# State products of two retention heads computed after the output projection

### What is the reference?

```
k_decay = jnp.exp((L - 1.0 - idx)[:, None] * log_gamma[None, :])
s_new = s * jnp.exp(L * log_gamma)[None, :, None, None] + jnp.einsum(
    'blhd,blhv->bhdv', k * k_decay[None, :, :, None], v)
...
x = x + gt1 * (merged @ lw['w_out'])
h2 = rms_norm(x, lw['norm2_g']) * (1.0 + sc2) + sh2
x = x + gt2 * hierarchical_moe(h2, ...)
return x, ret_state_new, k_rows, v_rows
```

### What does the change do?

The state products of heads 1 and 2 (`LATER`) no longer run in phase R. Once the operands of such a head are split, SyncE stores the four parts (keys high and low, values high and low, 3 MB for a head) in an unused part of the scratch `yg`; ScalarE and VectorE wait for these stores before they overwrite the buffers for the next head. In phase D the parts are loaded again into memory that the output projection has finished with (`load_later`), and TensorE computes the 48 products there (`late_state`), in the places of the five `stay_busy` calls that stand between the output projection and the experts. ScalarE takes the states out and issues their stores (`take_states`). Weight pieces whose buffers overlap the parts wait for the products.

```diff
@@ -54,6 +54,9 @@
 NEG = -1e30
 
 
+LATER = (1, 2)
+
+
 T_DEC, T_SMP, T_KDEC, T_KROW, T_QDEC = 0, 512, 640, 644, 646
 T_RET = 774
 
@@ -93,6 +96,12 @@
     pe.matmul(out, s_hi, m_hi, start=start, stop=False)
     pe.matmul(out, s_hi, m_lo, start=False, stop=False)
     return pe.matmul(out, s_lo, m_hi, start=False, stop=stop)
+
+
+def later_home(io, i):
+
+    rows = io["yg"][4 * P + 6 * P * i:4 * P + 6 * P * (i + 1)]
+    return rows.rearrange("(p a) c -> p (a c)", p=P).rearrange("p (t c) -> p t c", t=NP_T)
 
 
 def rows_of(w, c0):
@@ -186,7 +195,8 @@
         banks += [(f"V{h}", five), (f"G{h}", five), (f"AV{h}", four)]
         jobs += [("C", h, j) for j in (4, 0)] + unit() + [("C", h, j) for j in (1, 2, 3)]
         jobs += [("U", h, u) for u in range(8)]
-        jobs += [("S", h, 0), ("S", h, 1)]
+        if h not in LATER:
+            jobs += [("S", h, 0), ("S", h, 1)]
     pieces += ["GR1", "DQ0", "DK0"]
     banks += [("GR1", five), ("DQ0", five)]
     return Order(pieces, banks, jobs)
...
@@ -308,6 +319,10 @@
                     uses[name, p] = (pj_done, o.done[name, NT - 1])
                 elif name != "DK0":
                     uses[name, p] = (used, 1 + sum(s is used for s, _ in uses.values()))
+
+        def stored_for_later(eng, h):
+            if h - 1 in LATER:
+                eng.wait_ge(later_out, 64 * (LATER.index(h - 1) + 1))
 
         def job_done(eng, *job):
             eng.wait_ge(sm_done, o.job[job] + 1)
@@ -417,7 +432,19 @@
                     d, b = stream(4 * q + j)
                     sp.dma_start(io["o_state_s"][0, b, h, d * P:(d + 1) * P, :], S[:, q % 2 * 4 + j]).then_inc(S_out[q % 2], 16)
 
+            def store_later(h):
+                sp.wait_ge(kd_low, h + 1)
+                for t in range(NP_T):
+                    bank_taken(sp, f"V{h}", t)
+                home = later_home(io, LATER.index(h))
+                sp.dma_start(home[:, :, 0:RDK], kd_hi[:].bitcast(F32)).then_inc(later_out, 16)
+                sp.dma_start(home[:, :, RDK:2 * RDK], qk_r[:, 0:NP_T, 1].bitcast(F32)).then_inc(later_out, 16)
+                sp.dma_start(home[:, :, W:2 * W], v_hi[:, 0:NP_T].bitcast(F32)).then_inc(later_out, 16)
+                sp.dma_start(home[:, :, 2 * W:3 * W], v_lo[:].bitcast(F32)).then_inc(later_out, 16)
+
             def store_Sp(h):
+                if h in LATER:
+                    return
                 for d in range(2):
                     job_taken(sp, "S", h, d)
                     sp.dma_start(io["o_state_p"][0, 0, h, d * P:(d + 1) * P, :], S_p[:, d]).then_inc(Sp_out, 16)
@@ -533,8 +560,11 @@
                             load_S(h, 2)
                             store_S(h, 1)
                             load_S(h, 3)
+                            if h in LATER:
+                                store_later(h)
             assert u == NU, u
-            sp.wait_ge(Sp_out, RH * 32)
+            sp.wait_ge(Sp_out, (RH - len(LATER)) * 32)
+            sp.wait_ge(later_out, 64 * len(LATER))
             for i in range(2):
                 sp.wait_ge(S_out[i], 64 * 2 * RH)
             sp.wait_ge(mods_out, 16)
@@ -704,9 +734,11 @@
                     if h == 0:
                         for p in range(3):
                             split_hi("V0", p)
+                    stored_for_later(act, h)
                     take(first, lambda t: qk[:, t].rearrange("p a c -> p (a c)"), ACT.Copy)
                     split_hi(follow, 3)
                 else:
+                    stored_for_later(act, h)
                     take(first, lambda t: qk[:, t].rearrange("p a c -> p (a c)"), ACT.Sigmoid)
                     split_hi(f"BR{h - 1}", 3)
                 if h:
@@ -744,8 +776,9 @@
                 split_hi(follow, 3)
                 squares(h, 2)
                 squares(h, 3)
-                for d in range(2):
-                    take_state(h, d)
+                if h not in LATER:
+                    for d in range(2):
+                        take_state(h, d)
             for p in range(3):
                 split_hi("DQ0", p)
             take("GR1", lambda t: v[:, t], ACT.Sigmoid)
@@ -837,7 +870,8 @@
             def take_T(h, t):
                 job_done(dve, "T", h, t)
                 if h and t == ROPE_ORDER[0]:
-                    dve.wait_ge(Sp_out, 32 * h)
+                    dve.wait_ge(Sp_out, 32 * len([g for g in range(h) if g not in LATER]))
+                    stored_for_later(dve, h)
                 dve.tensor_copy(qkT[:, :, t * P:(t + 1) * P], job_bank("T", h, t)[:].rearrange("p (k c) -> p k c", c=P)) \
                    .then_inc(job_free("T", h, t), 1)
 
@@ -1188,8 +1222,9 @@
                     values(h, i)
                     if i == 0:
                         steps(h, 6)
-                state(h, 0)
-                state(h, 1)
+                if h not in LATER:
+                    state(h, 0)
+                    state(h, 1)
             project("GR1", *hT, lambda i: None)
             project("DQ0", *hT, lambda i: None)
 
@@ -1371,6 +1406,12 @@
+        self.later = [nc.alloc_sbuf_tensor_at(f"m_later{i}", [P, NP_T, 3 * W], F32R, offset=(hT + 8192, wt)[i]) for i in range(len(LATER))]
+        self.states = [[nc.alloc_sbuf_tensor_at(f"m_state{i}_{d}", [P, W], F32, offset=base + 40960 + 2048 * (2 * i + d)) for d in range(2)]
+                       for i in range(len(LATER))]
+        self.state_banks = (banks[2:4], banks[0:2])
+        self.later_in = [many(f"later_in{i}_", 2) for i in range(len(LATER))]
+        self.state_done, self.state_taken, self.state_out = sem("state_done"), sem("state_taken"), sem("state_out")
@@ -1447,6 +1488,30 @@
         for m in range(PIECES):
             yield m, (m - 4) // 12, (m - 4) % 12
 
+    def load_later(self, sp, i):
+        for a in range(2):
+            s = slice(2 * a, 2 * a + 2)
+            sp.dma_start(self.later[i][:, s].bitcast(F32), later_home(self.io, i)[:, s]).then_inc(self.later_in[i][a], 16)
+
+    def late_state(self, pe, i, t):
+        if t % 2 == 0:
+            pe.wait_ge(self.later_in[i][t // 2], 16)
+        w = self.later[i]
+        for d in range(2):
+            s = slice(d * P, (d + 1) * P)
+            low = slice(RDK + d * P, RDK + (d + 1) * P)
+            last = mm3(pe, self.state_banks[i][d][:], w[:, t, s], w[:, t, low], w[:, t, W:2 * W], w[:, t, 2 * W:3 * W], t == 0, t == NP_T - 1)
+            if t == NP_T - 1:
+                last.then_inc(self.state_done, 1)
+
+    def take_states(self, act, i):
+        for d in range(2):
+            act.wait_ge(self.state_done, 2 * i + d + 1)
+            act.activation(self.states[i][d][:], self.state_banks[i][d][:], ACT.Copy).then_inc(self.state_taken, 1)
+        act.wait_ge(self.state_taken, 2 * i + 2)
+        for d in range(2):
+            act.dma_start(self.io["o_state_p"][0, 0, LATER[i], d * P:(d + 1) * P, :], self.states[i][d][:]).then_inc(self.state_out, 16)
+
     def load_first(self, sp):
         for p in range(4):
             sp.dma_start(self.raw0[p][:], self.source(p)).then_inc(self.loaded0[p], 16)
@@ -1464,6 +1529,8 @@
                 if n == 112:
                     sp.wait_ge(self.w_tok_done, r + 1)
                     sp.dma_start(self.w_table.rearrange("(t p) c -> p t c", p=P), self.w_tok[:]).then_inc(self.w_tok_out, 16)
+                if n in (6, 12):
+                    sp.wait_ge(self.state_done, n // 3)
                 if n - RING >= 4:
                     sp.wait_ge(*self.piece_used(r, n - RING))
                 sp.dma_start(self.raw[self.slot(n)][:], self.source(n)).then_inc(self.loaded[self.slot(n)], 16)
...
@@ -1785,9 +1854,12 @@
 
             for e in range(EARLY):
                 slots(e)
+                if e == 0:
+                    pe.wait_ge(self.state_taken, 2)
                 stay_busy(2)
             turn_x(0)
             stay_busy(5)
+            pe.wait_ge(self.state_taken, 4)
             pe.wait_ge(self.t_lo, r * (2 * N_EXP) + 2)
             for p in range(4):
                 if p == 2:
@@ -2130,6 +2202,10 @@
             sp.dma_start(moe.iota[:], io["places"].broadcast_to([P, P])).then_inc(moe.consts, 16)
             sp.dma_start(moe.tok_in[:], io["tokens"]).then_inc(moe.consts, 16)
             for t in range(NT):
+                if t == NT - 1:
+                    for i in range(len(LATER)):
+                        sp.wait_ge(w_done, 2 * NT - 1 + i)
+                        moe.load_later(sp, i)
                 sp.wait_ge(h2_done, 2 * t + 2)
                 sp.dma_start(io["xg"][t * P:(t + 1) * P], K.h2[:, t]).then_inc(moe.h2_out, 16)
             sp.dma_start(moe.gt2[:, 0], bc(mod_rows[0:1, 3], [P, D_MODEL])).then_inc(moe.gt2_in, 16)
@@ -2376,8 +2452,10 @@
                 take_h2(NP_T, a)
             act.wait_ge(shifted, 1)
             act.activation(s4[:, 1], s4[:, 0], ACT.Exp).then_inc(exp_done, 1)
+            moe.take_states(act, 0)
             act.wait_ge(shifted, 2)
             act.activation(s1[:, 5], s1[:, 4], ACT.Exp).then_inc(exp_done, 1)
```

(25 more changed lines are left out.)

### Where does the old version spend its time?

One profiled execution on the slowest core, in us unless ns is written; L12 is line 12 of the kernel. 1 busy time (PEld: TensorE's weight loads), 2 busy tenths in 40 slices (PEclk: granted clock), 3 DMA queues, 4 the chain that ended last, 5 costly groups with the idle time before them and its releaser, 6 DMA issues.

```text
span 1489.8 us, 21889 instructions
## 1 busy us (share of the span) xinstructions
PE 1461.5 (98%) x8004; PEld 1158.5 (78%) x8004; DVE 837.7 (56%) x1456; ACT 659.5 (44%) x1083; POOL 303.2 (20%) x181
## 2 busy tenths in 40 slices
PE   8999999999999999999999999999999999999998
PEld 6777787778777877787877677777888888887885
DVE  3532532253225222221866778655365899988998
ACT  5323312331233123322446545645233478888883
POOL 1352233224313431233000000000321100001004
PEclk9999999999999999999999999999999999999999
DMA  9646565555556455433441353245831799999996
GB/s 324 216 125 204 170 192 140 187 191 184 158 185 208 144 167 197 161 99 91 159 142 43 111 168 133 71 153 178 276 124 43 267 372 404 403 365 402 399 393 230
DMA packets 156460, 304.61 MB, mean 204 GB/s; under 512 B 16752, under 2 KB 54520, under 8 KB 155972
## 3 DMA queue, kind: packets, MB, share of 16 engines
q1 hardware_dynamic: 152548, 292.72, 58.2%
q0 software_dynamic: 3808, 10.49, 2.0%
HBM read 258.45 MB, written 47.86 MB: 206 GB/s over the span
## 4 chain that ended last, share of the span: by engine, by line
PE 45%; DMA 4%; DVE 2%; issue 1%; ACT 1%; POOL 0%; DVEq 0%; ACTq 0%; SPq 0%; POOLq 0%
PE pj L93 11%; PE pj L95 11%; PE pj L94 11%; DMA m_raw<-w 2%; PE d_B L2731 1%; PE d_B L2758 1%; PE d_B L2750 1%; DMA d_kc<-cache_diff_k 1%; PE d_B L2792 1%; PE d_B L2740 1%; PE d_B L2898 1%; PE d_B L2719 1%; PE d_B L1762 1%; PE d_B L2769 0%; PE pj L1745 0%
## 5 line engine op out<-in xcount | busy, mean ns | idle before, releaser
L93 PE MATMUL pj<-ring_hi,hT_hi 128*128 128x512 f32 x880 | 364.1, 414 | 3.7 <-ACT d_q_rows L2193 2.4
L95 PE MATMUL pj<-ring_hi,hT_lo 128*128 128x512 f32 x880 | 345.2, 392 | 0.0
L94 PE MATMUL pj<-ring_lo,hT_hi 128*128 128x512 f32 x880 | 344.0, 391 | 0.0
L546 POOL TENSOR_TENSOR ring_lo<-ring_raw,ring_hi 128x1024 fp32r<-128x1024 f32 x79 | 190.7, 2414 | 462.6 <-ACT ring_hi L628 462.5
L1622 DVE TENSOR_TENSOR m_lo<-m_raw,m_hi 128x1024 fp32r<-128x1024 f32 x188 | 222.1, 1221 | 18.8 <-ACT m_hi L1528 17.3
L628 ACT ACTIVATE ring_hi<-ring_raw 128x1024 fp32r<-128x1024 f32 x79 | 83.5, 1059 | 313.8 <-DMA ring_raw<-w_in 272.8
L1528 ACT ACTIVATE m_hi<-m_raw 128x1024 fp32r<-128x1024 f32 x188 | 192.0, 1058 | 19.9 <-DMA m_raw<-w 17.8
L93 PEld LDWEIGHTS pj<-ring_hi,hT_hi 128*128 128x128 f32 x880 | 166.2, 189 | 41.8 <-issue 8.9
L95 PEld LDWEIGHTS pj<-ring_hi,hT_lo 128*128 128x128 f32 x880 | 165.4, 188 | 36.1
L94 PEld LDWEIGHTS pj<-ring_lo,hT_hi 128*128 128x128 f32 x880 | 166.4, 189 | 29.3 <-issue 1.0
L853 DVE SCALAR_TENSOR_TENSOR r_S<-r_S,g,r_sm 128x512 f32<-128x512 f32 x64 | 45.0, 745 | 128.4 <-PE r_sm L1094 128.4
(11 more groups left out here) (403 smaller groups left out, 2507.4 us busy)
## 6 DMA issues: line engine op xcount, KB each, us to landing
m_raw<-w SPq DMA_DIRECT2D x188, 512.0 KB, 9.8
ring_raw<-w_in SPq DMA_DIRECT2D x72, 512.0 KB, 3.8
r_S<-state_ret SPq DMA_DIRECT2D x64, 256.0 KB, 4.7
r_ada_raw<-w_ada SPq DMA_DIRECT2D x16, 1024.0 KB, 6.6
o_state_s<-r_S SPq DMA_DIRECT2D x64, 256.0 KB, 3.3
a_raw<-w_ada SPq DMA_DIRECT2D x16, 512.0 KB, 8.7
ring_raw<-w_in SPq DMA_DIRECT2D x32, 256.0 KB, 3.4
ring_raw<-w_br_ret SPq DMA_DIRECT2D x16, 512.0 KB, 4.5
```

What stands on the lines that cost most here:

```text
L93: pe.matmul(out, s_hi, m_hi, start=start, stop=False)
L94: pe.matmul(out, s_hi, m_lo, start=False, stop=False)
L95: return pe.matmul(out, s_lo, m_hi, start=False, stop=stop)
L546: pool.tensor_tensor(lo[:, p], raw[:, p], hi[:, p].bitcast(F32), ALU.subtract).then_inc(lo_done, 1)
```

### What were the times without the change?

| | before |
|---|---|
| median of 3 runs | 1493.19 us (1491.91 to 1493.68) |
| profiled execution, its own time | 1492.03 us |
| span of its trace | 1489.8 us, mean granted clock 0.998 |
| PE (TensorE products) busy | 1461.5 us, 98% |
| DVE (VectorE) busy | 837.7 us, 56% |
| ACT (ScalarE) busy | 659.5 us, 44% |
| POOL (GpSimd) busy | 303.2 us, 20% |
| DMA | 304.61 MB, mean 204 GB/s |

### What did the forecast say?

TensorE was taken to set the pace where work is removed: about 2.5 us gained per head, 5.0 us together, minus 1.2 us for the tail, 3.8 us faster. It predicted 1489.6 us, between 1484.3 and 1494.5 us.

### Did it help?

About level: a run takes 0.36% more time than it did.

The kernel after takes 1497.27 us (median; before 1491.95 us in the same runs), 1.0036 times the time before, interval 1.0029 to 1.0042: by this ratio 5.4 us slower. The forecast was 3.8 us faster, and the time lies outside its range.

A forecast was written before the change was run, and what follows sets the result against it.

The forecast's parts named there:

- The two heads free 10.9 us of TensorE: State products of heads 1 and 2, before the next projection: 24 products, 5.44 us for head 1; two heads free 10.9 us.
- The next projection's cross products will wait, because the loads of their states do not move; 2.9 us a head: Second half of next projection's cross products: would begin at 287.1 us, loads end about 290.2 us, TensorE waits about 2.9 us.
- After the wait the work goes on at the old pace: Work behind the wait in each head: unstated; the sum charges only the wait, leaving a gain of about 2.5 us.
- The tail costs 1.2 us: Router tail before the experts: 48 products replace filler, the last 12 ending 0.9 us late; 1.2 us charged with slipping turns.
- The parked operands (keys and values stored for the late products) move while the queues are lightly used, and are in time: Stores and later reloads of 6 MB of operands: queues lightly used, so they should be in time; no separate charge.
- The way to the slower side: Stores behind the state loads stretch each wait to 5.4 us, first parked load 3 us late: 1497 us; slower chance 0.15.

### Why was the prediction wrong?

The main cause: the state products covered a wait for data. With them gone, the cross products, which read the states of the sample streams, come before these states have landed: TensorE stands still 3.5 us in head 1 and 6.3 us in head 2, and then runs at 1.2 instead of 2.4 GHz (granted clock 0.50 and 0.51) for 5.9 and 4.1 us. In the traced execution 10.9 us of freed work bought 9.9 us of wait and about 5.0 us of slow clock; with 0.2 us that head 1 began earlier, the kernel was 3.8 us behind by the last retention head. The router tail, the stretch before the experts in which the 48 products now run, added 1.8 us. With the products of the two heads left out entirely, and nothing stored or computed later, the kernel was still slower (1.0020 times the time before, 1.0009 to 1.0032). With the second half of the cross products of these heads moved three projection steps back, the same change became a gain: 0.9952 (0.9938 to 0.9966).

The forecast set 10.9 us freed against 5.8 us of waits, nothing for the clock and 1.2 us for the tail. The trace shows 9.9, 5.0 and 1.8 us. Point by point:

- *The two heads free 10.9 us of TensorE.* Right: with the cross products moved out of the wait, the last head started 9.7 us earlier than before.
- *The next projection's cross products will wait, because the loads of their states do not move; 2.9 us a head.* Right as a mechanism, mis-sized as a term. The size was worked out for head 1 (by its own figures, 290.2 less 287.1, it is 3.1 us; 3.54 us measured) and carried over to head 2, where the wait was 6.33 us. The same sum from head 2's rows before gives 3.6 us: the loads' traffic ended at 435.5 us, and the second half of the cross products, begun near 437.3 us, would move to 431.9 us. The other 2.7 us have two parts. The loads did move: counted from the end of the value products they were issued 1.1 us later than before. And from their issue to the products that read them it took 6.9 us, where before the traffic ended 5.2 us after the issue. With nothing stored the loads were issued 0.9 us later too, took 5.6 us, and the wait was 4.8 us. So the stores may cost 1.5 us there; that is the difference of two single traces, and no run took the stores alone away. Why SyncE's issues took longer ahead of these loads stays open.
- *After the wait the work goes on at the old pace.* This step was never written down: the sum took a wait as so many us and no more. It is the largest term missed, 0 for 5.0 us, and in the two heads it turned a gain of 1.0 us (10.9 less 9.9) into a loss of 4.0 us. TensorE's granted clock was 1.00 up to the wait, 0.86 over the wait of head 1 and 0.50 in the 5.9 us behind it, where products of 128 x 512 followed each other at 0.43 us instead of 0.227 us. Filling the waits with unread products kept the clock at 1.00 in both heads and brought the last head forward by 4.3 us. It did not bring a gain over the kernel before (1.0019, 1.0006 to 1.0032): the waits and the tail remained. The Trainium skill describes the pattern in "TensorE: Matmul & The Clock Gate", section "HAM oscillation — how this bites in real kernels": a wait for a transfer throttles the engine, so that the next batch starts cold. The trace agrees: 0.50 behind the wait of 3.54 us. The Trainium skill gives in "TensorE: Matmul & The Clock Gate", section "Wait — 56ns, not 53.3ns?", 426.7 ns from start to start for 512 columns at the low clock and 215.7 ns at the high one. The 0.43 us here agrees with the first; at the high clock this kernel shows 0.227 us, and the measured pitch is the one to reckon with.
- *The tail costs 1.2 us.* Somewhat low: 1.8 us in the kernel after. The last 12 state products delayed the slot products, the first ones of the experts, by the 0.9 us foreseen. Another 0.9 us came earlier, where the sum had left 0.3 us: a wait of 0.54 us for the first operands loaded again, and six state products that took 0.5 us longer than the filler in whose place they stand. In two other traces with the late products the tail cost 3.0 and 2.6 us, as the clock fell there too (0.67 and 0.53 over 5.1 and 3.6 us).
- *The parked operands (keys and values stored for the late products) move while the queues are lightly used, and are in time.* Nearly: the first 3 MB were stored where the DMA engines had a busy share of 0.04 before (290 to 295 us; 1.06 with the stores), and in the tail TensorE waited 0.54 us for the first of the operands.
- *The way to the slower side: the 3 MB stores stretch the waits to the whole 5.4 us and the parked load is late, 1497 us.* The time is the one measured, by another road, and that the number fits is luck. Without any store the waits were there (3.8 and 4.8 us), in the tail TensorE waited 0.54 us for the first operands and not 3 us, and the 5.0 us of the clock are left out of that sentence.

One slip of writing changes nothing: 3.8 us off 1493.19 us is 1489.4 us, not 1489.6 us.

### What carries over to other kernels?

Before work is taken off the busiest engine, look for what it was covering: find the next instruction that reads a transfer, and when that transfer lands. If it lands after the new time of that instruction, move the reader back by the same amount along with the change, as was done here with the second half of the cross products (0.9952 of the time before). A bare wait on TensorE is to be priced with the stretch at the lower clock that may follow it (about 5.0 us behind 9.9 us of waits here), and each instance of it is to be read in the trace, not one for all.

### What did the hardware show that was not expected?

Behind waits of 3.5 and 6.3 us the granted clock was 0.50 and 0.51, and it stayed there for 5.9 and 4.1 us although TensorE was busy again. In the kernel after that made about 5.0 us beside 9.9 us of waiting, so the waits cost half as much again as their length. Products that nobody reads, put into the waits, kept the clock at 1.00 while the state loads and the stores ran beside them at 289 to 312 GB/s.

The clock also fell where no such wait stood before it. In the router tail of the kernel in which the cross products were moved back it was 0.67 from 1146.42 to 1151.50 us, and the longest wait of TensorE in the 20 us before was 0.74 us; in the kernel after, with the same products in the tail, it stayed at 1.00. What made the difference no run here shows.
